# First feed-forward chunks: modulation columns of the next panels ahead of most products of the present ones, with constant products between, and four larger panel transfers

### What does this kernel compute?

```python
def ada_mod(cvec, w, b):
    # cvec (B, D) -> (B, N_MOD, D)
    return (jax.nn.silu(cvec) @ w + b).reshape(cvec.shape[0], N_MOD, D_MODEL)

def swiglu(h, w1, w3, w2):
    return (jax.nn.silu(h @ w1) * (h @ w3)) @ w2

    h = rmsnorm(x, norm_ffn1) * (1.0 + m(1)) + m(0)
    x = x + 0.5 * m(2) * swiglu(h, w1_ffn1, w3_ffn1, w2_ffn1)
```

### What was edited?

Step 0's columns come first, followed by 20 products on constants into bank 5. Then in each step j the chunks of h are formed, 4 of the 14 products run, then (for j below 3) 8 products on constants into bank 6 and the columns of step j+1, then the other 10 products of step j. The results of the constant products are not used. The panels of m 0 and m 1 of one step are stored together, so that one transfer with rows of 4096 f32 (16 KB) brings them, four instead of eight; the first weight pair is issued after the first of them, as before. The other 28 panel transfers take rows of 2048 f32 (8 KB) instead of 1024 (4 KB). The bytes stay the same.

```diff
-        self.wada_d = dram("w_ada", [72, 128, 1024])
+        self.wada0_d = dram("w_ada0", [4, 128, 4096])
+        self.wada_d = dram("w_ada", [28, 128, 2048])
...
-    def constant_mm(self, n):
-        c = self.chip
-        self.bank(7, None)
-        self.wait_ge(("ones",), ("rmask",))
+    def constant_mm(self, n, b):
+        c = self.chip
+        self.wait_ge(("ones",), ("rmask",), self.emptied.get(b))
         for i in range(n):
-            self.mm(c.ps[:, 7, :], c.onesB[:], c.rmask[:], i == 0, i == n - 1)
+            self.mm(c.ps[:, b, :], c.onesB[:], c.rmask[:], i == 0, i == n - 1)
...
     def load_ada0(self, i):
         c = self.chip
-        off = 96 * KB + i * 4 * KB
-        self.load(c.bf(off, 2048).rearrange("p (a f) -> p a f", f=1024), c.wada_d[2 * i:2 * i + 2].rearrange("a p f -> p a f"), "r%d" % off, ("ada0", i))
+        off = 96 * KB + i * 8 * KB
+        self.load(c.bf(off, 4096), c.wada0_d[i], "r%d" % off, ("ada0", i))
...
-        i = 2 * panel_index(m, j)
-        self.load(c.bf(off, 2048).rearrange("p (a f) -> p a f", f=1024), c.wada_d[i:i + 2].rearrange("a p f -> p a f"), "r%d" % off, ("adap", m, j))
+        self.load(c.bf(off, 2048), c.wada_d[(m - 2) * 4 + j], "r%d" % off, ("adap", m, j))
...
-        for i in range(8):
+        for i in range(4):
             u.load_ada0(i)
-            if i == 1:
+            if i == 0:
                 u.load_w13(p0)
...
+        self.first_columns(0)
+        u.constant_mm(20, 5)
         for j in range(4):
-            u.ada_mm(0, j, 96 * KB + 8 * j * KB, ("ada0", 2 * j), True, ("mod", 1, j))
-            u.ada_mm(1, j, 100 * KB + 8 * j * KB, ("ada0", 2 * j + 1), False, None)
-            for m in range(2):
-                u.ada_add(m, j, 1, ("ada", 1, j))
-            u.derive_gm1(j)
             for kc in (2 * j, 2 * j + 1):
                 for blk in t:
                     u.pre_h(j, kc, blk)
                     u.h_at[(kc, blk)] = ("h", blk, kc)
-            for part, f, blk, ba, bb in first:
-                u.first_mm(p0, part, j, f, blk, (ba, bb))
+            u.first_mm(p0, 11, j, 0, 0, (0, 2))
+            if j < 3:
+                u.constant_mm(8, 6)
+                self.first_columns(j + 1)
+            u.first_mm(p0, 21, j, 1, 0, (1, 3))
+            u.first_mm(p0, 12, j, 0, 1, (4, 5))
             u.first_mm(p0, 22, j, 1, 1, (7,))
...
+    def first_columns(self, j):
+        u = self.u
+        for m in range(2):
+            u.ada_mm(m, j, (96 + 8 * j + 4 * m) * KB, ("ada0", j), m == 0, ("mod", 1, j))
+        for m in range(2):
+            u.ada_add(m, j, 1, ("ada", 1, j))
+        u.derive_gm1(j)
```

More of the change, by code:

```diff
@@ L68, in cm_off @@
     return (112 if blk < 2 else 144) * KB + j * 2 * KB + (blk % 2) * KB
-def panel_index(m, j):
-    return 2 * j + m if m < 2 else 8 + (m - 2) * 4 + j
 class Chip:
@@ L250, in skip @@
         return None
-    load_vec = load_x = load_ada0 = load_small = load_ada = load_col = load_at = skip
+    load_vec = load_x = load_ada0 = load_small = load_ada = load_at = skip
     consts = silu_c = square = stats = root = roots = skip
     pre = apply = final = warm_silu = ada_mm = ada_add = derive_gm1 = derive = pre_h = constant_mm = skip
-    first_mm = first_silu = first_gate = ada_col = neg_consts = spill = reload = fetch = skip
+    first_mm = first_silu = first_gate = neg_consts = spill = reload = fetch = skip
     lr = v_unit = ktok = decay = scan = qk = ea_f = g_unit = conv_begin = conv_mm = conv_u = conv_taps = wout = skip
@@ L1070, in load_ada @@
         self.wait_ge(*after)
-        i = 2 * panel_index(m, j)
-        self.load(c.bf(off, 2048).rearrange("p (a f) -> p a f", f=1024), c.wada_d[i:i + 2].rearrange("a p f -> p a f"), "r%d" % off, ("adap", m, j))
-    def load_col(self, m, k, off, *after):
-        c = self.chip
-        self.wait_ge(*after)
-        self.load(c.bf(off, 1024), c.wada_d[2 * panel_index(m, k // 2) + k % 2], "c%d" % off, ("adac", m, k))
+        self.load(c.bf(off, 2048), c.wada_d[(m - 2) * 4 + j], "r%d" % off, ("adap", m, j))
     def load_w13(self, p, *after):
@@ L1317, in ffn1 @@
         u.warm_silu()
-        first = [(11, 0, 0, 0, 2), (21, 1, 0, 1, 3), (12, 0, 1, 4, 5)]
+        first = [(11, 0, 2), (21, 1, 3), (12, 4, 5)]
+        self.first_columns(0)
+        u.constant_mm(20, 5)
         for j in range(4):
-            u.ada_mm(0, j, 96 * KB + 8 * j * KB, ("ada0", 2 * j), True, ("mod", 1, j))
-            u.ada_mm(1, j, 100 * KB + 8 * j * KB, ("ada0", 2 * j + 1), False, None)
-            for m in range(2):
-                u.ada_add(m, j, 1, ("ada", 1, j))
-            u.derive_gm1(j)
             for kc in (2 * j, 2 * j + 1):
@@ L1336, in ffn1 @@
         p1 = self.up_of(0, 0, 0, 1, t)
-        self.first_evict(p0, *first[0][::3], first[0][4])
-        self.first_evict(p0, *first[1][::3], first[1][4])
+        self.first_evict(p0, *first[0])
+        self.first_evict(p0, *first[1])
         u.s_sum(p1, 1, ("stats", 1))
-        self.first_evict(p0, *first[2][::3], first[2][4])
+        self.first_evict(p0, *first[2])
         u.t_sum(0, 0, t, 2, 1, None)
@@ L2058, in _core_inputs @@
     ada = panels(f(inp["w_ada"])[0], 128)
-    order = [m * 4 + j for j in range(4) for m in range(2)] + list(range(8, 36))
     wd = f(inp["w_decay"])[0]
@@ L2068, in _core_inputs @@
         "cst": np.ascontiguousarray(cst),
-        "w_ada": np.ascontiguousarray(ada.reshape(36, 2, 128, 1024)[order].reshape(72, 128, 1024)),
+        "w_ada0": np.ascontiguousarray(ada[:16].reshape(2, 4, 2, 128, 1024).transpose(1, 3, 0, 2, 4).reshape(4, 128, 4096)),
+        "w_ada": np.ascontiguousarray(ada[16:].reshape(28, 2, 128, 1024).transpose(0, 2, 1, 3).reshape(28, 128, 2048)),
         "w_qk": np.ascontiguousarray(qk[[0, 2, 1, 3]]),
```

### What did one profiled run look like?

How to read it: one execution, slowest core, us unless ns; L and a number is a source line. 1 busy time by engine, 2 the same in 40 slices (tenths; PEclk the granted TensorE clock), 3 DMA queues, 4 the chain that set the end, 5 groups by cost and what they waited for, 6 DMA issues and landing times.

```text
span 1186.0 us, 20110 instructions; the slowest of 8 cores (1180.4 to 1186.0 us)
## 1 busy us (share of the span) xinstructions
PE 1125.2 (95%) x6200; PEld 525.7 (44%) x6200; DVE 853.9 (72%) x1433; ACT 574.8 (48%) x986; POOL 166.4 (14%) x278
## 2 busy tenths in 40 slices
PE   3699999999999998999999999999999999999996
PEld 0244444444444443444454444444444444444445
DVE  3377777797676779685488867577787987788636
ACT  5244145645434447686656445443244545524423
POOL 3012000001101000141345322000000000001100
PEclk9699999999999999999999999999999999999999
DMA  9999998338996982010512373084184328437804
GB/s 222 163 136 165 197 166 172 72 91 186 167 165 101 162 178 50 15 27 18 101 28 60 94 141 73 2 145 86 36 137 86 63 41 141 86 90 146 156 1 143
DMA packets 39415, 127.82 MB, mean 108 GB/s; under 512 B 3984, under 2 KB 10640, under 8 KB 31248
## 3 DMA queue, kind: packets, MB, share of 16 engines
q0 software_dynamic: 26496, 100.90, 50.9%
q1 hardware_dynamic: 12816, 25.63, 6.5%
HBM read 208.54 MB, written 14.68 MB: 188 GB/s over the span
## 4 chain that ended last, share of the span: by engine, by line
PE 80%; DVE 7%; DMA 5%; issue 4%; ACT 2%; POOL 1%; DVEq 0%; ACTq 0%; POOLq 0%
PE ps L271 79%; DMA sb_arena<-w_ada 5%; DVE sb_arena L771 4%; DVE sb_arena L768 3%; ACT sb_arena L584 1%; ACT ps L584 1%; POOL sb_arena L1055 1%; PE ps L463 0%; DVEq L230 0%; ACT L584 0%; POOL sb_arena L1147 0%; ACTq L230 0%; DVE sb_modT L771 0%; DVE sb_der L768 0%; DVEq L2011 0%
## 5 line engine op out<-in xcount | busy, mean ns | idle before, releaser
L271 PE MATMUL ps<-sb_arena 128*128 128x512 bf16 (+3 forms) x5392 | 1077.5, 362 | 29.5 <-DVE sb_arena L768 9.5
L271 PEld LDWEIGHTS ps<-sb_arena 128*128 128x128 bf16 (+1 forms) x5392 | 488.6, 98 | 596.5 <-issue 69.5
L771 DVE TENSOR_TENSOR sb_arena<-sb_arena 128x1024 bf16<-128x1024 bf16 (+5 forms) x582 | 327.6, 592 | 57.6 <-ACT sb_arena L584 37.0
L584 ACT ACTIVATE sb_arena<-ps 128x512 f32<-128x512 f32 (+1 forms) x383 | 220.5, 598 | 171.9 <-PE ps L271 165.6
L584 ACT ACTIVATE ps<-ps 128x512 f32<-128x512 f32 x228 | 131.9, 580 | 252.7 <-PE ps L271 205.7
L768 DVE SCALAR_TENSOR_TENSOR sb_arena<-ps,sb_der,sb_arena 128x512 f32<-128x512 f32 (+1 forms) x192 | 138.5, 725 | 56.2 <-PE ps L271 44.9
L771 DVE TENSOR_TENSOR ps<-ps,sb_arena 128x512 f32<-128x512 f32 x172 | 119.9, 699 | 79.4 <-ACT ps L584 44.9
L771 DVE TENSOR_TENSOR sb_arena<-sb_arena,ps 128x512 bf16<-128x512 f32 (+1 forms) x192 | 131.1, 683 | 50.1 <-PE ps L271 42.4
L584 ACT ACTIVATE sb_arena<-sb_arena 128x512 bf16<-128x512 f32 (+4 forms) x193 | 120.9, 658 | 76.8 <-DVE sb_arena L768 55.2
L1055 POOL DMA_DIRECT2D sb_arena<-w_ffn x56 | 30.2, 545 | 550.9 <-PE ps L271 550.5
L584 ACT ACTIVATE sb_arena<-sb_arena,sb_modT,sb_der 128x512 bf16<-128x512 f32 x64 | 51.6, 812 | 58.6 <-DVE sb_arena L771 32.9
(11 more groups left out here) (48 smaller groups left out, 220.1 us busy)
## 6 DMA issues: line engine op xcount, KB each, us to landing
sb_arena<-w_ffn POOLq DMA_DIRECT2D x44, 1024.0 KB, 11.8
sb_arena<-w_ada POOLq DMA_DIRECT2D x36, 512.0 KB, 21.5
sb_arena<-w2q_ffn POOLq DMA_DIRECT2D x16, 640.0 KB, 16.1
sb_arena<-w2q_ffn POOLq DMA_DIRECT2D x12, 768.0 KB, 14.3
sb_arena<-xspill SPq DMA_DIRECT2D x6, 1024.0 KB, 11.3
y<-sb_arena SPq DMA_DIRECT2D x24, 256.0 KB, 3.8
sb_arena<-x POOLq DMA_DIRECT2D x4, 1024.0 KB, 12.6
sb_arena<-x SPq DMA_DIRECT2D x4, 1024.0 KB, 15.1
```

The costliest lines, as they stand in the source:

```text
L271: return self.h.matmul(out, lhsT, rhs, start=start, stop=stop, skip_group_check=onto)
L584: return self.h.activation(out=out, in_=in_, func=func, **kw)
L771: return self.h.tensor_tensor(out=out, in0=in0, in1=in1, op=op)
```

### How long did it take before?

| | before |
|---|---|
| time, median of 3 | 1185.36 us (1185.30 to 1185.93) |
| the profiled execution's own time | 1187.61 us |
| its span, slowest core (core 7) | 1186.0 us (cores: 1180.4 to 1186.0) |
| mean granted TensorE clock, core 7 | 0.986 |
| busy share: PE, DVE, ACT, POOL | 95%, 72%, 48%, 14% |
| DMA packets; MB; mean rate | 39,415; 127.82; 108 GB/s |

### What was predicted before the run?

Transfers were to limit the first 65 us for longer; the first pair's end moves from 65.24 to near 60.2 us, 5 us, slow products take 2 us back in part: 3.8 us gained, 1181.5 us, range 1177.5 to 1185.5.

### What happened to the run time?

The edit hardly moved the run time (-0.19%).

The kernel after takes 1184.13 us as the median of 21 executions, the kernel before, measured beside it, 1186.22 us: a ratio of 0.9981, 95% interval 0.9974 to 0.9987, or 2.1 us gained. The ratio leaves out one slow execution of each kernel, at about 1370 us (in that of the kernel after, the cores of one die had a granted clock of 0.83 to 0.85, the others 0.99). The profiled execution of the kernel after took 1183.02 us; its cores span 1179.1 to 1181.4 us, core 0 being the slowest, where those of before span 1180.4 to 1186.0 us. The granted clock is 0.994 to 0.998 on all cores (before 0.986 to 0.995).

What follows compares the result with a forecast made beforehand.

Steps and rivals of the forecast that it cites:

- the band of 0.2%: Whole kernel: time within 0.2% of the kernel before, chance 0.22, against 0.69 for faster and 0.09 for slower.
- three stops: First 65 us: three of TensorE's 1.65 us stops for columns, bias and h vanish, since 10 products cover them.
- the panels: First 65 us: transfers limit longer; panels estimated at 46 us for step 2 and 52.5 us for step 3.
- the 5 us of the first pair's end: End of the first weight pair's products: near 60.2 us instead of 65.24 us, the last 22 at 0.22 us each.
- what the queue takes back: Second weight pair, due near 59 us, and the filled queue behind it may hold a little of the gain.
- the price of the clock: Waits before 39.46 us and later may drop the clock: some ten products at 0.45 us take back 2 us in part.
- the slower ending: Clock stays down, 24 constants cost 11 us ahead of the columns, step ends near 67 us: 1187.5 us; slower, chance 0.09.
- Longer rows: Panel transfers: longer rows may quicken them; no size was given, since no profile row showed by how much.

### Why was the prediction right in its way and too high in its sum?

The forecast was a gain of 3.8 us on the 1185.36 us then known, 1181.5 us in a range of 1177.5 to 1185.5; measured were 2.1 us and 1184.13 us, a ratio of 0.9981 (0.9974 to 0.9987). The time lies inside the range and the direction is right, but the gain is little more than half of the forecast: by its middle value it falls just into the band of 0.2% that had a chance of 0.22, and its interval reaches into the gains above 0.2% that had 0.69. In what follows, the first pair's end is the issue of the fourth weight pair, which waits for the last product of the first pair.

**The cause.** The gain comes from the work order of TensorE, with the constant products behind it: columns of the next step ahead of ten products of the present one, so that the bias, the gain and h are formed while TensorE works. With all transfers put back to their old form this still takes 0.9982 (0.9973 to 0.9991) of the time before; the larger transfers alone take 0.9996, an interval of 0.9987 to 1.0005 that holds 1. Without the constants the ratio is 0.9987, so by the middle values the order carries about two thirds and the constants a third; their intervals overlap, and times alone do not part them. The timelines do: on the median core the columns of step 3 start at 55.5 us before (54.1 in a second profile), 53.0 us with the order alone and 52.9 us with the constants too, so the order moves them. From there to the first pair's end the median core needs 9.9 us with the order alone and 8.5 us with the constants; the granted clock from 50 to 60 us is 1.00 on all eight cores with them, and 0.69 to 0.93 on six without. Without constants the latest core ends its first pair at 65.3 us, with them at 62.5, before at 66.9 and 66.5 in the two profiles.

**Right: three stops go.** The prediction said that three stops of 1.65 us vanish; the profile after has none of them.

**Right about the panels, partly by luck about the pace.** The prediction put the panels of steps 2 and 3 at 46 and 52.5 us by the transfer rate, and made them the limit. The columns start at 46.58 and 52.62 us on core 0, but there TensorE comes to them after the panels have landed, held by slow products and by the constants. Only two cores of the kernel after wait for panels in these steps, until 45.44 us on core 3, and until 45.69 and 52.47 us on core 4. Without the constants all eight cores wait for step 3's panels, until 52.4 to 54.1 us, so the panels did come about when forecast. The wait for step 1's panels, until 38.5 to 40.0 us, stands on every core. With half of the panels' bytes it is gone, the first pair ends at 56.1 instead of 61.5 us on the median core, and the kernel takes 1176.83 us.

**Mis-sized: the 5 us of the first pair's end.** The prediction took 65.24 us as the old end, from core 7, whose program ended last, and 60.2 us as the new one. The new one was 61.5 us on the median core: after step 3's columns, 32 products take 7.7 us up to the end on core 0 (61.16 less 53.42), 0.24 us each, where the prediction reckoned 0.22, less than the 0.23 of the long run it had read. The old one is 62.9 to 66.9 us, median 64.8, in one profile of the kernel before, and 61.3 to 66.5, median 63.3, in another. So a median core had 1.9 to 3.3 us to win, not 5; the latest core won 4.0 to 4.5 us. Core 7 had lost more clock than most (0.63, 0.66 and 0.72 in the three stretches from 30 us; core 0 of the same execution had 1.00, 0.83 and 0.83), and the core that does so is not the same in each execution.

The latest core of this stage is also not always the last at the end. In the first profile of before, core 5 ended its first pair last (66.9 us) and its program at 1184.4 us; core 7 ended at 1186.0 us, since behind the first pair it waited 1.7 us for panels between 112 and 176 us and lost another 1.7 us near 690 us. There, behind the same wait, the same products took 8.12 us on core 7 at a granted clock of 0.83 from 690 to 700 us, and 6.44 us on core 5 at 1.00:

```profile
691.84 8.12 PE L271 MATMUL ps<-sb_arena 128*128 128x512 bf16 x41 [1.77 <-POOL sb_arena L1147]
691.91 6.44 PE L271 MATMUL ps<-sb_arena 128*128 128x512 bf16 x41 [1.77 <-POOL sb_arena L1147]
```

The same loss stands on one core of the second profile of before (core 6) and on the slowest core of the profile after (core 0). The change does not touch it, and it falls on one core or another.

**Allowed for: what the queue takes back.** The prediction let the second weight pair, due near 59 us, and the queue hold "a little". The transfers were not quicker, so a core that ends early meets a weight pair that comes when it always came: with the change VectorE waited for it until 59.16 to 60.40 us on five of eight cores, and the next 12.1 us of work became 12.5 to 13.4 us there. The lead of the median core over the two profiles of before was 3.3 and 1.9 us at the first pair's end and 2.7 and 1.3 us at the issue of the fifth weight pair, near 75 us; the median spans of the programs differ by 2.65 and 1.35 us. So on the median core about 0.6 us is taken back at once, and hardly anything later. With half of the panels no core lost anything in those 12 us. Waits for panels between 112 and 176 us, up to 1.0 us on a core with the change, stand in both kernels, up to 1.7 us before.

**Allowed for, at most half of it paid: the price of the clock.** The prediction reckoned that ten products at half speed take 2 us back in part. Slow products happened on six of eight cores: 14 products in 4.86 us on core 0 after a wait of 3.14 us, at a granted clock of 0.83 from 40 to 50 us. Core 4 did 13 products in 3.10 us at 1.00, but then waited 0.50 and 0.58 us for panels. From step 1's columns to the first pair's end the two cores at 1.00 needed 21.7 and 21.8 us, the four at 0.83 needed 21.8, and the two at 0.72 and 0.73 needed 22.7 and 22.8. Ahead of a transfer that has still to land, the lower clock cost nothing on four cores and about 1 us on two. Behind the last panel there is nothing left to wait for: without the constants, a core with 0.69 needed 11.2 us from step 3's columns to the end instead of 8.5. The Trainium skill, "TensorE: Matmul & The Clock Gate", section "What's actually happening", says that "the default state is throttled, and activity releases the throttle"; core 0 agrees, with 0.83 in the 10 us behind its wait and 1.00 in the next 10 us of nearly unbroken work, while core 4 kept 1.00 through a wait of 2.91 us.

**Not met: the slower ending.** It needed a clock that stays down under the constants. On core 0 the first 20 constant products took 5.83 us (0.29 each), each later group of eight 1.89 us (0.24 each), and these groups filled time in which TensorE would have waited for panels: without them the waits of steps 2 and 3 were 1.91 and 1.71 us on that core, with them there are none.

**Longer rows.** The prediction left them open. Core 0 moved 160 to 168 GB/s after and 159 to 168 before in the stretches from 30 to 60 us, and no gain shows in the time. The Trainium skill, "DMA: Bandwidth & Descriptors", section "Bandwidth", advises transfers of at least 1 MiB; here the step from 0.5 to 1 MB written a transfer (1 to 2 MB read) shows no gain, with the DMA engines busy throughout (share 1.01 to 1.02 from 20 to 60 us on every core).

### What carries over to other kernels?

Read the spread over the cores before sizing a gain from the slowest one. Here one stage varied by 4 to 5 us between cores, its median core won 1.9 to 3.3 us, its latest core 4.0 to 4.5 us, and the kernel 2.1 us; which core is last at the end was also decided elsewhere. When a stage is shortened, look at the next transfer in the queue: if it does not come sooner, it takes part of the gain back (about 0.6 us here). Filler products paid here where the work behind them was not itself waiting for a transfer: they shortened the stretch behind the last panel by 1.4 us on the median core, and ahead of it they took time that would have been a wait.

### What did the runs show of the hardware?

With TensorE idle for 3.14 us the 14 products behind ran partly at the lower clock (4.86 us, mean granted clock 0.83 from 40 to 50 us); on another core of the same execution, idle for 2.91 us, 13 products took 3.10 us at 1.00. So a similar stop may or may not cost the clock. It is the same late in the kernel before: behind a wait of 1.77 us for GpSimd, the same 41 products took 6.44 us on seven cores and 8.12 us on one. The same start of the same kernel, with the same bytes on each core, differed by 4.0 us between cores in one execution and 5.2 us in another, and two late cores of one execution (2 and 5, 65.8 and 66.9 us) were late in the next (65.4 and 66.5), while a third (7) went from 65.2 to 62.7 us.
